# A new order inside the groups of an SSD layer, and its output product begun among the chunks of the last group

### What does this kernel compute?

```python
def ssd_scan(x, dt, a, bm, cm, h0):            # chunks of 128 tokens, 8 groups of 4 heads
    def step(hs, inp):
        acs = jnp.cumsum(dtc * a, axis=1)
        lmat = jnp.exp(jnp.where(tri, acs_i - acs_j, -jnp.inf))
        mm = cb * lmat * dtc                    # cb = C B^T of the chunk
        y = mm @ xc + (cc @ hs) * jnp.exp(acs)
        h_new = hs * jnp.exp(acs[:, -1]) + bc^T @ (w_end * xc)
        return h_new, y

def ssd_mixer(h, w_in, ...):
    z, xbc, dt = jnp.split(h @ w_in, ...)
    xbc = jax.nn.silu(centred_dwconv(xbc, conv_w, conv_b))      # -> xs, bm, cm
    y_f, h_f = ssd_scan(xs, dt[:, :, 0], a[0], bm, cm, h0[:, 0])
    y_b, h_b = ssd_scan(flip(xs), flip(dt[:, :, 1]), ...)
    y = y_f + flip(y_b) + d_skip[:, None] * xs
    y = rmsnorm(y * jax.nn.silu(z), norm_g)     # over 2048 channels
    return y @ w_out, jnp.stack([h_f, h_b], axis=1)
```

### What was edited?

In `ssd_pe`, `ssd_dve`, `ssd_act`, `ssd_pool` and `ssd_sync` the steps of groups 0 to 6 stand in a new order, and the last group has a list of its own. Nothing is computed differently. In the last group SP loads, in the place of the missing slabs, two slabs of `ssd_w_out` laid out for the first two output tiles (`FIRST_OUT[1]`); ACT makes the high halves of y (`y_halves`, into the room of `h_hi` and `h_lo`, free once the last input tile is done) and DVE the low ones (`y_low`, in place), one k-block at a time among its other work; and PE does 28 blocks of the product (`first_out`: k-blocks 0 to 13 of tile 0, then of tile 1) between and after the chunks. The other four blocks of these tiles, k = 14 and 15, need the last group's y. The sum of the squares goes to two other PSUM banks (`top`), tile m of the product to bank pair m mod 3, the residual to a place in `room` (`x_home`) since `xT` shares its bytes with `h_lo`. The fence between scan and product and `out_act` are gone, and so is the fence's drain on POOL. The mLSTM's early product is the same code in a form for both layers.

```diff
             for g in range(GROUPS):
+                if g == LAST:
+                    load_slab("z", g)
+                    first_out_slab(sp, 1, 0)
+                    load_rows(g, 2)
+                    load_rows(g, 3)
+                    first_out_slab(sp, 1, 1)
+                    load_rows(g, 4)
+                    continue
                 load_slab("z", g)
                 load_rows(g, 2)
+                if g < LAST:
+                    load_slab("x", g + 1)
                 load_unit(g, 0)
-                if g < LAST:
-                    load_state(g + 1)
-                    load_slab("x", g + 1)
                 load_rows(g, 3)
                 load_unit(g, 1)
                 load_rows(g, 4)
+                if g < LAST:
+                    load_state(g + 1)
                 if g < LAST - 1:
                     load_slab("BC", g + 2)
                 load_unit(g, 2)
                 if g < LAST:
                     load_rows(g + 1, 0)
+                load_unit(g, 3)
+                if g < LAST:
                     load_rows(g + 1, 1)
-                load_unit(g, 3)
...
+                if g == LAST:
+                    half(0)
...
+                    half(1)
+                    turn(g, 0)
+                    if g:
+                        pe.wait_ge(S["s_y_read"], NT * g)
+                    else:
+                        pe.wait_ge(S["s_dve_in"], ACS_READ)
+                    cb(g, (LC, 0))
+                    turn(g, 1)
+                    cb(g, (1, 2, 3)).then_inc(S["s_cb_done"], 1)
+                    turn(g, 2)
+                    turn(g, 3)
+                    turn(g, 4)
+                    update(g, 0)
+                    half(2)
+                    update(g, 1)
+                    chunk(g, 0)
+                    update(g, 2)
+                    half(3)
+                    chunk(g, 1)
+                    final_state(g)
+                    first_out(pe, 1, 0, 2)
+                    chunk(g, 2)
+                    first_out(pe, 1, 2, 4)
+                    first_out(pe, 1, 4, 6)
+                    chunk(g, 3)
+                    chunk(g, 4)
+                    first_out(pe, 1, 6, 8)
+                    first_out(pe, 1, 8, 10)
+                    first_out(pe, 1, 10, 12)
+                    first_out(pe, 1, 12, 14)
+                    first_out(pe, 1, 14, 16)
+                    first_out(pe, 1, 16, 18)
+                    first_out(pe, 1, 18, 20)
+                    pe.wait_ge(S["s_sq_added"], GROUPS)
+                    for c in range(2):
+                        for part in (slice(0, 512), slice(512, TOK)):
+                            mm = pe.matmul(top[:, part], ones[:], s_acc[:, c, part], start=(c == 0), stop=(c == 1))
+                    mm.then_inc(S["s_rms_done"], 1)
+                    first_out(pe, 1, 20, 22)
+                    first_out(pe, 1, 22, 24)
+                    first_out(pe, 1, 24, 26)
+                    first_out(pe, 1, 26, 28)
+                    continue
                 half(0)
-                half(1)
...
+                half(1)
...
                 turn(g, 2)
-                half(2)
                 turn(g, 3)
                 turn(g, 4)
-                half(3)
+                half(2)
                 update(g, 0)
                 update(g, 1)
+                half(3)
                 half(4)
                 update(g, 2)
-                final_state(g)
                 half(5)
                 chunk(g, 0)
+                final_state(g)
                 half(6)
+                ada_unit(g, 0)
                 chunk(g, 1)
-                ada_unit(g, 0)
                 half(7)
+                half(8)
                 ada_sum(g, 0)
+                chunk(g, 2)
                 ada_unit(g, 1)
-                half(8)
-                chunk(g, 2)
                 ada_sum(g, 1)
-                ada_unit(g, 2)
                 half(9)
                 chunk(g, 3)
+                ada_unit(g, 2)
+                half(10)
                 ada_sum(g, 2)
-                half(10)
+                half(11)
+                ada_unit(g, 3)
+                ada_sum(g, 3)
                 chunk(g, 4)
-                ada_unit(g, 3)
-                half(11)
-                ada_sum(g, 3)
```

DVE, groups 0 to 6, and the new lists of the last group:

```diff
+            def y_low(k):
+                dve.wait_ge(y_high, y_before(1) + k + 1)
+                dve.scalar_tensor_tensor(out=yT_r[:, k], in0=yT[:, k], scalar=pcol(col("ssd_norm_g", k)),
+                                         in1=y1_hi[k].bitcast(F32), op0=ALU.mult, op1=ALU.subtract).then_inc(y_split, 1)
...
+                if g == LAST:
+                    if g:
+                        read_y(g - 1, 4)
+                    taps(dve, "x1", g)
+                    if g:
+                        gate(g - 1)
+                    weights(g, 0)
+                    ends(g, 0)
+                    ends(g, 1)
+                    ends(g, 2)
+                    state(g, 0)
+                    state(g, 1)
+                    read_y(g, 0)
+                    weights(g, 1)
+                    state(g, 2)
+                    ends(g, 3)
+                    y_low(0)
+                    weights(g, 2)
+                    y_low(1)
+                    read_y(g, 1)
+                    y_low(2)
+                    y_low(3)
+                    weights(g, 3)
+                    y_low(4)
+                    read_y(g, 2)
+                    y_low(5)
+                    weights(g, 4)
+                    read_y(g, 3)
+                    y_low(6)
+                    y_low(7)
+                    y_low(8)
+                    y_low(9)
+                    y_low(10)
+                    y_low(11)
+                    y_low(12)
+                    y_low(13)
+                    read_y(LAST, 4)
+                    gate(LAST)
+                    y_low(14)
+                    dve.wait_ge(S["s_rms_done"], 1)
+                    dve.tensor_scalar(s_rstd, top[:, 0:TOK], 1.0 / INNER, EPS, ALU.mult, ALU.add).then_inc(S["s_rms_root"], 1)
+                    y_low(15)
+                    continue
+                if g:
+                    read_y(g - 1, 4)
                 taps(dve, "x1", g)
                 if g:
```

```diff
                 if more:
                     taps(dve, "C", g + 1)
+                weights(g, 1)
                 read_y(g, 0)
+                read_y(g, 1)
+                ada_take(g, 0)
                 weights(g, 2)
-                read_y(g, 1)
-                ada_out(g, -1)
+                ada_take(g, 1)
+                ada_put(g, 0)
+                read_y(g, 2)
                 weights(g, 3)
-                ada_out(g, 0)
-                read_y(g, 2)
                 weights(g, 4)
+                ada_put(g, 1)
+                ada_take(g, 2)
+                read_y(g, 3)
+                ada_take(g, 3)
                 if more:
                     taps(dve, "x0", g + 1)
```

ACT and POOL in the last group, and the step of the early product:

```diff
+            def y_halves(k):
+                act.wait_ge(S["s_y_ready"], k // 2 + 1)
+                if k == 0:
+                    act.wait_ge(S["s_pj_done"], len(TILE_SEQ))
...
+                    decay(g, 1)
+                    copy_z("z0", g)
+                    copy_z("z1", g)
+                    y_halves(0)
+                    decay(g, 2)
+                    silu_z(LAST)
+                    y_halves(1)
+                    act.wait_ge(S["s_fin_done"], g + 1)
+                    if g:
+                        act.wait_ge(S["s_fin_stored"], 32 * g)
+                    act.activation(fl(s_fin), bank(5), ACT.Copy).then_inc(S["s_fturned_copied"], 1)
+                    y_halves(2)
+                    y_halves(3)
+                    decay(g, 3)
+                    y_halves(4)
+                    y_halves(5)
+                    y_halves(6)
+                    decay(g, 4)
+                    y_halves(7)
+                    y_halves(8)
+                    y_halves(9)
+                    y_halves(10)
+                    y_halves(11)
+                    y_halves(12)
+                    y_halves(13)
+                    squares(LAST)
+                    y_halves(14)
...
+                if g == LAST:
+                    mask(g, 0)
+                    split_slab(pool)
+                    split_slab(pool, OUT_DMAS[1][0])
+                    mask(g, 1)
+                    if g:
+                        add_squares(g - 1)
+                    mask(g, 2)
+                    mask(g, 3)
+                    pool.wait_ge(S["s_fturned_copied"], g + 1)
+                    for d in range(2):
+                        dst = out["new_ssd"][0, 0, d, GH * g:GH * (g + 1)].rearrange("(a h) w n -> (h w) a n", a=2)
+                        pool.dma_start(dst, s_fin[:, 2 * d:2 * d + 2]).then_inc(S["s_fin_stored"], 16)
+                    mask(g, 4)
+                    split_slab(pool, OUT_DMAS[1][1])
+                    add_squares(LAST)
+                    continue
...
```

(18 more changed lines are left out.)

261 lines of the change are left out of this document (133 added, 128 removed).

### What does the profiler show before the change?

One profiled execution on the slowest core, in us unless ns is written; L12 is line 12 of the kernel. 1 busy time (PEld: TensorE's weight loads), 2 busy tenths in 40 slices (PEclk: granted clock), 3 DMA queues, 4 the chain that ended last, 5 costly groups with the idle time before them and its releaser, 6 DMA issues.

```text
span 2850.0 us, 39058 instructions
## 1 busy us (share of the span) xinstructions
PE 2584.1 (91%) x16499; PEld 2235.8 (78%) x16499; DVE 1235.6 (43%) x1782; ACT 885.8 (31%) x1753; POOL 1412.2 (50%) x808
## 2 busy tenths in 40 slices
PE   7999998878888788679899999999999998999987
PEld 7976667877777677669889798798798798976667
DVE  3165553665555555551342241242331613255553
ACT  3134441344343343430232132122131201244431
POOL 2544455464455554445354554555554454554442
PEclk8999999899888899879899999999999998999998
DMA  7342211244344342323121221221221232221001
GB/s 252 105 121 84 78 45 42 86 144 130 101 124 144 111 126 82 85 68 103 40 69 60 67 91 45 70 88 60 74 84 45 96 99 70 61 69 27 25 16 67
DMA packets 293392, 238.89 MB, mean 84 GB/s; under 512 B 61102, under 2 KB 276720, under 8 KB 292196
## 3 DMA queue, kind: packets, MB, share of 16 engines
q1 hardware_dynamic: 286384, 203.00, 24.0%
q10 hardware_dynamic: 2404, 21.22, 1.9%
q0 software_dynamic: 4432, 12.19, 1.2%
HBM read 212.28 MB, written 24.09 MB: 83 GB/s over the span
## 4 chain that ended last, share of the span: by engine, by line
PE 76%; DVE 13%; ACT 5%; POOL 4%; issue 2%; DMA 1%; ACTq 0%; SPq 0%; POOLq 0%; DVEq 0%
PE ps L252 12%; PE ps L255 11%; PE ps L256 11%; PE ps L245 4%; PE ps L246 4%; PE ps L247 4%; PE ps L1193 3%; PE ps L1257 3%; PE ps L2528 3%; PE ps L1239 2%; PE ps L1588 2%; DVE room L1893 2%; PE ps L1591 2%; PE ps L1592 2%; PE ps L1137 2%
## 5 line engine op out<-in xcount | busy, mean ns | idle before, releaser
L271 POOL TENSOR_TENSOR w_hi<-ring,ones 128x1024 fp32r<-128x1024 f32 x212 | 423.5, 1998 | 724.1 <-DMA ring<-in_ssd_w_in_dram 157.4
L272 POOL TENSOR_TENSOR w_lo<-ring,w_hi 128x1024 fp32r<-128x1024 f32 x212 | 531.0, 2505 | 16.6
L252 PE MATMUL ps<-h_hi,w_hi 128*128 128x320 f32 x1120 | 359.7, 321 | 14.6 <-DVE h_lo L639 5.9
L256 PE MATMUL ps<-h_hi,w_lo 128*128 128x320 f32 x1120 | 350.3, 313 | 0.0
L255 PE MATMUL ps<-h_lo,w_hi 128*128 128x320 f32 x992 | 309.9, 312 | 0.0
L1402 POOL TENSOR_TENSOR room<-room 128x640 f32<-128x640 f32 (+1 forms) x148 | 164.8, 1151 | 242.1 <-DVE room L1342 242.1
L252 PE MATMUL ps<-room_r,w_hi 128*128 128x320 f32 x832 | 265.4, 319 | 9.3 <-DVE room_r L763 8.0
L256 PE MATMUL ps<-room_r,w_lo 128*128 128x320 f32 x832 | 260.0, 313 | 0.0
L1588 PE MATMUL ps<-h_hi,w_hi 128*128 128x320 f32 x736 | 253.3, 344 | 1.8 <-POOL w_lo L272 0.9
L1591 PE MATMUL ps<-h_lo,w_hi 128*128 128x320 f32 x736 | 242.7, 330 | 0.0
L1592 PE MATMUL ps<-h_hi,w_lo 128*128 128x320 f32 x736 | 241.9, 329 | 0.0
(11 more groups left out here) (385 smaller groups left out, 5535.6 us busy)
## 6 DMA issues: line engine op xcount, KB each, us to landing
yT<-in_ada_w_dram SPq DMA_DIRECT2D x28, 1024.0 KB, 7.9
ring<-in_ssd_w_in_dram SPq DMA_DIRECT2D x48, 512.0 KB, 4.9
ring<-in_ml_w_in_dram SPq DMA_DIRECT2D x48, 512.0 KB, 4.5
room<-acs_rows SPq DMA_DIRECT2D x80, 256.0 KB, 5.3
ring<-in_mla_w_in_dram SPq DMA_DIRECT2D x24, 512.0 KB, 4.9
hT<-in_ada_w_dram SPq DMA_DIRECT2D x12, 1024.0 KB, 5.1
xT<-x_rows ACTq DMA_DIRECT2D x4, 2560.0 KB, 10.3
room<-in_ada_w_dram SPq DMA_DIRECT2D x8, 1024.0 KB, 13.4
```

The costliest lines, as they stand in the source:

```text
L252: mm = pe.matmul(wide(b)[:, c], hi, x_hi[:, c], start=start, stop=False)
L256: mm = pe.matmul(wide(b)[:, c], lo, x_hi[:, c], start=False, stop=stop)
L271: pool_t.after(pool.tensor_tensor(hi, raw, one.broadcast_to(raw.shape), ALU.mult))
L272: pool.tensor_tensor(lo, raw, hi.bitcast(F32), ALU.subtract).then_inc(w_split, 1)
```

### What were the times without the change?

| | us |
|---|---|
| median of 3 runs | 2856.78 (2854.98 to 2861.24) |
| the profiled execution | 2851.83, span 2850.0 |
| PE busy | 2584.1 (91% of the span) |
| POOL busy | 1412.2 |
| DVE busy | 1235.6 |
| ACT busy | 885.8 |

### What did the forecast say?

PE, busy 91% of the span, was taken as the bound, so reordering wins back only idle and low-clock time: -44 (groups 0 to 5) + 0 (group 6) - 25 (last group, product) = -69, giving 2788 us, range 2760 to 2826.

### What happened to the run time?

New time over old: 0.975, so faster.

The changed kernel takes 2791.98 us (median; 2783.22 to 2801.31), the kernel before 2859.01 (2854.98 to 2863.95) beside it: a ratio of 0.975, with a 95% interval of 0.9718 to 0.9782. The prediction was 2788, in a range of 2760 to 2826. The profiled execution took 2783.48 us (span 2781.7), against 2851.83 before: 68.3 us of span.

What follows compares the result with a forecast made beforehand.

Steps and rivals of the forecast that it cites:

- (a): Turns in groups 0 to 5: the third waits 1.2 us for `copy_in`, which ACT does after `decay` of chunk 0.
- (b): Updates in groups 0 to 5: the first waits 0.7 us, the second 5.0 for `ends(1)` behind POOL's `add_squares`.
- (c): Conditioning in groups 0 to 5: waits of 1.29 and 5.48 us go; two hand-offs of 0.6 each remain, 1.2 together.
- (d): Chunk 3 in groups 0 to 5: waits 6.0 us behind POOL's masks and split, 3.6 if DVE wins both races.
- The clock: Groups 0 to 5: two falls of PE's clock, after (b) and (d), 2 us each, 4.0 a group.
- The group: Groups 0 to 5: 79.6 us each in place of 87.0, 7.4 less, -44 for six.
- Group 6: Group without conditioning, its z slab's timing holding in either order: 0 us, bounds -3 and +3.
- The last group: From its first half to the product's end: 175 us in place of 200.3, -25, bounds -31 and -15.
- 1: Rival, chance 0.17: POOL's chain sets the pace, x slab or chunk 2's mask later; group 84 to 85 us, kernel 2817.
- 3: Rival, chance 0.05: slower, the chain of states on DVE loses to POOL; group 101 us, kernel 2916.
- 4: Rival, chance 0.04: early blocks stall on `y_low` and put off the chunks; last group gains 0, kernel 2813.
- Rival 2: Chance 0.16: more comes back, DVE wins its races and the clock stays up; -59 and -31, kernel 2767.

Runs made afterwards that it cites:

- e_squares: The changed kernel, but POOL adds the squares in groups 0 to 6 only after DVE's third of four `ends` pieces: 2753.5 us, 0.963 of the kernel before.
- e_mask: The changed kernel with POOL's mask for chunk 3 between the two halves of the x slab's split in groups 0 to 6: 2748.4 us, 0.959 of the kernel before.
- e_fin: The changed kernel with `final_state` back ahead of `half(5)` and chunk 0 in groups 0 to 6: 2759.7 us, 0.967 of the kernel before.
- e_both: The changed kernel with the edits of `e_squares` and `e_mask` together: 2724.3 us, 0.952 of the kernel before.
- e_behind: The changed kernel with the first six blocks of the output product behind chunk 4 of the last group: 2792.5 us, 0.975 of the kernel before.
- e_cond: The kernel before with only the conditioning moved (units, sums, their copies and additions, and `read_y` on DVE): 2775.5 us, 0.970 of the kernel before.

### Why was the prediction right?

The mechanisms were those named, but that the time came within 4 us of the forecast is luck: misses cancelled at three places, inside the group, inside the last group, and between the layer and what follows it. Point by point, measured in the changed kernel's trace:

- (a) turns: 1.2 us of waiting forecast, 0.21 measured. Over-sized; `copy_in` was there in time for all but one turn.
- (b) updates: 0.7 and 5.0 forecast; none before the first, 4.38 before the second. The cause is shown by `e_squares`: POOL's `add_squares` against the multiplications of `ends`.
- (c) the sums: 0.6 each forecast, 0.55 measured, in two places.
- (d) chunk 3: 6.0 (3.6 with won races) forecast, 4.46 measured. DVE lost both races, as forecast (L2072 at 940.93 took 2.24 us and L2080 2.65). The links, mask, split, mask, are shown by `e_mask` and the first one by `e_fin`; 1.6 us of it is `final_state`'s new place.
- The work of a group at full clock: 61.5 us forecast. It is 63.5: `e_both`'s group 4 has PE busy for that long at a granted clock of 1.00 (row below).
- The clock: two falls of 2 us were charged. PE is busy for 68.3 us in the changed kernel's group 4, so the clock costs 68.3 - 63.5 = 4.8.
- The group: 79.6 forecast, 78.6 measured, -50.6 in six where -44 stood. The waits were 3.9 us too large in the sum (14.1 against 10.2), the work 2.0 and the clock 0.8 too small: the group is near by luck too.
- Group 6: 0 forecast. From the first half of group 6 to that of group 7 are 1114.89 - 1041.1 = 73.8 us, 72.9 before: +0.9. The z slab was waited for, 2.51 us, as the bounds allowed.
- The last group: -25 forecast, -29.5 measured. Up to chunk 4's end the waits were forecast at 25.8 us and are 15.9. Among them are those before blocks 1, 4 and 5, 4.6, 10 and 2.5 forecast and 2.68, 4.76 and 0.47 measured. I had let the split of the second slab hold `weights` of chunk 3 and the low halves; but POOL's mask for chunk 4 stands ahead of that split and itself waited 5.17 us for its rows, asked for behind the slab, so that the split began only at 1162.32. Block 4 waited for a low half that the mask held up instead (2.96 us in place of 0.87). Yet chunk 4 ended only 2.3 us earlier than forecast, at 58.4 in place of 60.7, since the sum charged no fall of the clock before it, and the clock of that stretch is 0.85. Behind chunk 4 PE needs 112.4 us, 114.3 forecast.
- What is gained behind chunk 4 (142.4 us before, 112.4 now) is 13.8 us of waiting, and 16.3 of busy time: six blocks fewer, and a clock of 1.00 in place of 0.89. That the early blocks' place among the chunks is worth 6.6 us is shown by `e_behind`.
- The sum: -69 was forecast. From the first group's first half to the product's end it was -50.6 + 0.9 - 29.5 = -79.2. With the first group starting 1.7 us later in the new trace, the product's end came 77.4 earlier. (The table's layer, 75.6 shorter, begins at the transposes, which the change moved forward inside a group.) One term the sum never had: it took the 1487 us behind the layer as fixed, and they are not, by 10 to 20 us from one execution to another. Nine of them went the wrong way, so that 68.3 were left of the 77.4.

```profile
848.50:915.60 67.10, 63.56 (x524) 57.83 (x523) 49.70 (x66) 34.80 (x74) 48.19 (x20) 1.00 0.55 157
```

Of the rivals, 1 (POOL's chain one operation later), 3 and 4 didn't come. `half(8)`, forecast to be 0.4 us from waiting, never waited, but that chain was just as tight as thought: in group 4 the first half of the x slab is split at 930.48 and `half(8)` starts at 930.86. Rival 2's amount came half, more in the layer and not seen in the time; its mechanism did not, as DVE lost the races before chunk 3 and the clock fell at both waits.

What the prediction didn't ask is the most useful thing here: what the conditioning gives alone. Its own sum had two new or longer waits, 5.0 and 6.0 us a group, set against 14 to 16 gained. The second belongs to `final_state`'s move, which the conditioning doesn't need. Priced alone by the same rows, with that wait left out and two falls of the clock gone, the conditioning gives 87.0 - 9.6 - 4.2 = 73.2 us a group, and 72.8 was measured. That is said afterwards: the expectation of `e_cond` still charged POOL's chain and came to 6 to 8 us. `e_cond` is ahead of the change by 17 us of time, 11 of layer.

### What carries over to other kernels?

Price the parts of a reordering one by one, not only their sum: here one part gained 14.2 us a group and the others, made with it, gave 5.8 back. When an engine's wait ends just where another engine's long operation on the same memory ends, move that operation behind what it holds up, and look what it stands against there: the same two lines took 35 us off the layer in one order of the kernel and added 6 in another. And before a gain of a few us is read from whole times, see by how much the stretch that wasn't touched differs between executions.

### What did the runs show of the hardware?

A wait costs more than its length where the clock falls behind it: 2.7 us less of waiting before the second `update` was worth 6 us, 3 of them clock. How much more differs. Behind the wait of 4.46 us before chunk 3 in the changed kernel the chunk took 2.83 us and the unit 1.94, in place of 1.53 and 1.07; behind one of 4.45 at the same place in `e_squares`, where the wait earlier in the group was 1.68 and not 4.38, they took 2.80 and 1.41. Behind the waits of 1.68 and 1.69 before the second `update` the clock did not fall (1.13 us each). With both edits the stretch of `e_both` stands at a clock of 0.98, against 0.91:

```profile
573.00:1045.00 472.00, 441.28 (x3527) 402.58 (x3527) 342.81 (x441) 239.12 (x514) 324.13 (x136) 0.98 0.51 148
```

And after a stretch in which PE is busy two thirds of the time, one and the same program ran at a granted clock of 1.00 over the next 30 us in one execution and of 0.72 in another, 65 matmuls apart.
